# Choosing experts by a mask over all 32, with token parts in natural order and another order of copies, turns and ranks

### Which function is being tuned?

```python
x1 = layer_norm(ALPHA * x + merged @ w_o)
lg = x1 @ w_rg + b_rg                     # 4 groups
g  = top_1(lg); g_w = softmax(lg)[g]
le = x1 @ w_re + b_re                     # 4 groups x 8 experts
e1, e2 = top_2(le[g]); e_w = softmax([le[e1], le[e2]])
y = sum over e in (e1, e2) of g_w * e_w * (silu(x1 @ w_gate[e]) * (x1 @ w_up[e])) @ w_down[e]
x2 = layer_norm(ALPHA * x1 + y)
pe = p @ w_ple                            # "embedding", needs no x1
```

### Which lines change?

The group choice no longer folds the chosen group's eight logits into one row of eight; all logits of other groups are pushed to a very low value by a mask, and both experts are chosen among 32. The exponentials' inputs and the final weights `c1`, `c2` are computed later. `x_part` keeps the natural column order, and the gather's stationary operand is every eighth column. ScalarE takes the copies of the turned `x1` ahead of the high parts, TensorE turns the embeddings before the last tile and adds five idle products, and the rank products run in two steps, the first on `Mt` alone.

```diff
-                nc.scalar.copy(in_groups(x_part[t][:, :]), grouped(x1[:, t, :])).then_inc(high_set, 1)
+                nc.scalar.copy(x_part[t][:, :], x1[:, t, :]).then_inc(high_set, 1)
             norm(1)
             columns(x1T, 0, x1t_ps, x1t_a)
             norm(2)
-            part_high(0)
             act.wait_ge(x1t_ps, 3)
             nc.scalar.copy(x1T[:, 0:4, P:2 * P], four(bank[2], P)).then_inc(x1t_a, 1)
+            columns(x1T, 1, x1t_ps, x1t_a)
             norm(3)
-            columns(x1T, 1, x1t_ps, x1t_a)
-            part_high(1)
-            columns(x1T, 2, x1t_ps, x1t_a)
+            part_high(0)
             for t in range(TILES):
                 act.wait_ge(pt_ps, t + 1)
                 nc.scalar.copy(pT[...], four(bank[t], ROWS[t])[...]).then_inc(pt_out, 1)
-            act.wait_ge(rt_dl, 1)
-            nc.scalar.activation(dl4[:], dl4[:], ACT.Exp).then_inc(rt_exp, 1)
+            columns(x1T, 2, x1t_ps, x1t_a)
+            part_high(1)
             act.wait_ge(rt_ps, 1)
...
+            act.wait_ge(rt_dl, 1)
+            nc.scalar.activation(dl4[:], dl4[:], ACT.Exp).then_inc(rt_exp, 1)
...
+            columns(x1T, 2, x1t_ps, x1t_v)
             dve.wait_ge(stored, 16 * 7)
             part_low(0)
-            columns(x1T, 2, x1t_ps, x1t_v)
-            part_low(1)
...
             first_max(lg, 4, m_g, c4, g_id)
-            V.tensor_tensor(dl4[:], lg, over_last(m_g, 4), ALU.subtract).then_inc(rt_dl, 1)
-            link(V.tensor_tensor(oh4[:], over_tiles(iota32[:, 0:4], 4), over_last(g_id, 4), ALU.is_equal))
-            for t in range(TILES):
-                last = V.tensor_tensor(le_m[:, t, :]..., logits[:, t, 4:36]..., oh4[:, t, :]..., ALU.mult)
-            link(last)
-            for t in range(TILES):
-                last = V.tensor_reduce(le_s[:, t, :], le_m[:, t, :].rearrange("p (g e) -> p e g", g=4), AX.X, ALU.add)
-            link(last)
-            first_max(le_s[:], 8, m1, c8a, i1)
...
-            first_max(lt8[:], 8, m2, c8b, i2)
...
+            link(V.tensor_tensor(off4[:], c4[:], over_last(g_id, 4), ALU.is_gt))
+            link(V.scalar_tensor_tensor(experts_of(le_m), off4[:]..., -3e38, experts_of(logits[:, :, 4:36]), ALU.mult, ALU.add))
             i32 = over_tiles(iota32, 32)
+            first_max(le_m, 32, m1, c32, e1)
+            link(V.tensor_tensor(E1[:], i32, over_last(e1, 32), ALU.is_equal))
+            link(V.scalar_tensor_tensor(le_m, E1[:], -3e38, le_m, ALU.mult, ALU.add))
+            first_max(le_m, 32, m2, c32, e2)
+            link(V.tensor_tensor(E2[:], i32, over_last(e2, 32), ALU.is_equal))
+            V.tensor_tensor(Mt[:], E1[:], E2[:], ALU.add).then_inc(m_hot, 1)
             V.tensor_tensor(GG[:], i32, over_last(e1, 32), ALU.is_gt)
             link(V.tensor_tensor(G2[:], i32, over_last(e2, 32), ALU.is_gt))
-            V.tensor_tensor(Mt[:], E1[:], E2[:], ALU.add).then_inc(m_hot, 1)
             V.tensor_tensor(GG[:], GG[:], G2[:], ALU.add).then_inc(m_hot, 1)
-            dve.wait_ge(rt_exp, 2)
-            ... s_g, c1, c2
+            V.tensor_tensor(dl4[:], lg, over_last(m_g, 4), ALU.subtract).then_inc(rt_dl, 1)
+            V.tensor_tensor(ex[:, :], m2[:, :], m1[:, :], ALU.subtract).then_inc(rt_dl, 1)
...
-            dve.wait_ge(high_set, TILES)
-            last_part_low(0)
+            part_low(1)
             dve.wait_ge(rank_ps, 1)
...
             permutation(0)
+            dve.wait_ge(high_set, TILES)
+            last_part_low(0)
             last_part_low(1).then_inc(low_set, 1)
+            dve.wait_ge(rt_exp, 2)
+            ... s_g, c1, c2
...
                 if t == 2:
+                    turn_embeddings()
+                    idle_products(3)
                     turn_tile(x1, t, x1t_ps, x1_set)
-                    turn_embeddings()
+                    idle_products(2)
...
-            pe.wait_ge(m_hot, 2)
+            pe.wait_ge(m_hot, 1)
...
-            starts(0, True, False)
-            starts(1, False, False)
             ... products of Mt
+            pe.wait_ge(m_hot, 2)
+            starts(0, False)
+            starts(1, False)
-            starts(2, False, True).then_inc(rank_ps, 1)
+            starts(2, True).then_inc(rank_ps, 1)
...
-                    last = mm(gather_bank(j)[:, 0:320], x_part[part][:, P * (j % KD):P * (j % KD + 1)], PT[...], ...)
+                    last = mm(gather_bank(j)[:, 0:320], every_eighth(x_part[part], j % KD), PT[...], ...)
```

More of the change, by code:

```diff
@@ L261, in hybrid_step @@
         logits = tiny(3, 36)
-        c4, c8a, c8b, oh8a, le_s = tiny(3, 4), tiny(3, 8), tiny(3, 8), tiny(3, 8), tiny(3, 8)
-        oh4, dl4, lt8 = tiny(3, 4), tiny(3, 4), tiny(3, 8)
+        c4, c32 = tiny(3, 4), tiny(3, 32)
+        off4, dl4 = tiny(3, 4), tiny(3, 4)
         both = tiny(6, 32)
@@ L269, in hybrid_step @@
         Mt = c_rank = tiny(3, 32)
-        m_g, g_id, s_g, m1, i1, m2, i2, ex, c1, c2, e1, e2 = (tiny(3) for _ in range(12))
+        m_g, g_id, s_g, m1, m2, ex, c1, c2, e1, e2 = (tiny(3) for _ in range(10))
         places = tiny(6)
@@ L352, in unit, with every_eighth @@
             return ring[:, slot, :].rearrange("p (k n) -> p k n", k=k)
[L354 to L360, removed]
+        def every_eighth(v, k):
+            return v.rearrange("p (q k) -> p k q", k=KD)[:, k, :]
         def level(n):
@@ L851, in _ @@
                 r = slice(64 * h, 64 * h + 64)
-                last = nc.scalar.copy(in_groups(x_part[4][r, :])[:, :, r], grouped(x1[r, 2, 0:512]))
+                last = nc.scalar.copy(x_part[4][r, half_of(h)], x1[r, 2, 0:512])
             last.then_inc(high_set, 1)
+            act.wait_ge(rt_dl, 1)
+            nc.scalar.activation(dl4[:], dl4[:], ACT.Exp).then_inc(rt_exp, 1)
             act.wait_ge(rt_dl, 2)
@@ L1276, in part_low @@
                 dve.wait_ge(high_set, t + 1)
-                V.tensor_tensor(in_groups(x_part[2 + t][:, :]), grouped(x1[:, t, :]), in_groups(x_part[t][:, :].bitcast(F32)), ALU.subtract).then_inc(low_set, 1)
+                V.tensor_tensor(x_part[2 + t][:, :], x1[:, t, :], x_part[t][:, :].bitcast(F32), ALU.subtract).then_inc(low_set, 1)
             def last_part_low(h):
                 r, other = slice(64 * h, 64 * h + 64), slice(64 - 64 * h, P - 64 * h)
-                return V.tensor_tensor(in_groups(x_part[4][other, :])[:, :, r], grouped(x1[r, 2, 0:512]), in_groups(x_part[4][r, :].bitcast(F32))[:, :, r], ALU.subtract)
+                return V.tensor_tensor(x_part[4][other, half_of(h)], x1[r, 2, 0:512], x_part[4][r, half_of(h)].bitcast(F32), ALU.subtract)
+            columns(x1T, 2, x1t_ps, x1t_v)
             dve.wait_ge(stored, 16 * 7)
             part_low(0)
-            columns(x1T, 2, x1t_ps, x1t_v)
-            part_low(1)
             def over_last(v, n):
@@ L1310, in _ @@
             first_max(lg, 4, m_g, c4, g_id)
-            V.tensor_tensor(dl4[:], lg, over_last(m_g, 4), ALU.subtract).then_inc(rt_dl, 1)
-            link(V.tensor_tensor(oh4[:], over_tiles(iota32[:, 0:4], 4), over_last(g_id, 4), ALU.is_equal))
-            for t in range(TILES):
-                last = V.tensor_tensor(le_m[:, t, :].rearrange("p (g e) -> p g e", g=4), logits[:, t, 4:36].rearrange("p (g e) -> p g e", g=4),
-                                       oh4[:, t, :].unsqueeze(2).to_broadcast([P, 4, 8]), ALU.mult)
@@ L1316, in _ @@
-            link(last)
-            for t in range(TILES):
-                last = V.tensor_reduce(le_s[:, t, :], le_m[:, t, :].rearrange("p (g e) -> p e g", g=4), AX.X, ALU.add)
-            link(last)
-            first_max(le_s[:], 8, m1, c8a, i1)
-            link(V.tensor_tensor(oh8a[:], over_tiles(iota32[:, 0:8], 8), over_last(i1, 8), ALU.is_equal))
-            link(V.scalar_tensor_tensor(lt8[:], oh8a[:], -3e38, le_s[:], ALU.mult, ALU.add))
-            first_max(lt8[:], 8, m2, c8b, i2)
@@ L1324, in _ @@
-            V.tensor_tensor(ex[:, :], m2[:, :], m1[:, :], ALU.subtract).then_inc(rt_dl, 1)
-            V.scalar_tensor_tensor(e1[:, :], g_id[:, :], 8.0, i1[:, :], ALU.mult, ALU.add)
-            link(V.scalar_tensor_tensor(e2[:, :], g_id[:, :], 8.0, i2[:, :], ALU.mult, ALU.add))
-            i32 = over_tiles(iota32, 32)
-            V.tensor_tensor(E1[:], i32, over_last(e1, 32), ALU.is_equal)
-            V.tensor_tensor(E2[:], i32, over_last(e2, 32), ALU.is_equal)
+            link(V.tensor_tensor(off4[:], c4[:], over_last(g_id, 4), ALU.is_gt))
@@ new lines, in experts_of @@
+            def experts_of(v):
+                return v.rearrange("p t (g e) -> p t g e", g=4)
+            link(V.scalar_tensor_tensor(experts_of(le_m), off4[:].unsqueeze(3).to_broadcast([P, 3, 4, 8]), -3e38, experts_of(logits[:, :, 4:36]), ALU.mult, ALU.add))
+            i32 = over_tiles(iota32, 32)
+            first_max(le_m, 32, m1, c32, e1)
+            link(V.tensor_tensor(E1[:], i32, over_last(e1, 32), ALU.is_equal))
+            link(V.scalar_tensor_tensor(le_m, E1[:], -3e38, le_m, ALU.mult, ALU.add))
@@ L1336, in _ @@
```

(31 more changed lines are left out.)

### What does the profiler show before the change?

One profiled execution on the slowest core, in us unless ns is written; L12 is line 12 of the kernel. 1 busy time (PEld: TensorE's weight loads), 2 busy tenths in 40 slices (PEclk: granted clock), 3 DMA queues, 4 the chain that ended last, 5 costly groups with the idle time before them and its releaser, 6 DMA issues.

```text
span 559.0 us, 9691 instructions
## 1 busy us (share of the span) xinstructions
PE 528.8 (95%) x3681; PEld 383.9 (69%) x3681; DVE 287.3 (51%) x622; ACT 193.3 (35%) x366; POOL 64.8 (12%) x91
## 2 busy tenths in 40 slices
PE   7999989999999999999999999999999899979992
PEld 7999878888899998768655454544444445446771
DVE  3543866564575796775832222222221222378877
ACT  4544654443463361353222111111111121264433
POOL 2000012321442520000000000000000000033010
PEclk9999999999999999969999999999999999989997
DMA  8998356755331970294899999999999999991101
GB/s 272 380 349 265 121 169 201 246 192 174 120 105 53 331 258 21 82 421 173 331 374 402 428 422 422 421 421 421 421 422 422 422 421 420 383 315 44 57 38 56
DMA packets 48794, 153.69 MB, mean 275 GB/s; under 512 B 3376, under 2 KB 28149, under 8 KB 36336
## 3 DMA queue, kind: packets, MB, share of 16 engines
q1 hardware_dynamic: 43778, 138.25, 64.5%
q0 software_dynamic: 3936, 12.60, 6.7%
q10 hardware_dynamic: 1046, 2.37, 1.2%
HBM read 150.43 MB, written 2.90 MB: 274 GB/s over the span
## 4 chain that ended last, share of the span: by engine, by line
PE 73%; DMA 10%; DVE 9%; ACT 2%; issue 2%; POOL 2%; SPq 1%; DVEq 1%; ACTq 0%; POOLq 0%
PE bank L1697 19%; PE bank L2028 17%; DMA ring<-in_w_up_dram 9%; PE bank L2041 7%; PE bank L1640 4%; PE bank L1891 3%; PE bank L2050 2%; PE bank L1967 2%; PE bank L1657 2%; PE bank L2132 2%; PE bank L1936 2%; PE bank L1752 1%; DMA vec<-in_lam_k_dram 1%; PE bank L2034 1%; DVE arena L1230 1%
## 5 line engine op out<-in xcount | busy, mean ns | idle before, releaser
L2028 PE MATMUL bank<-ring,arena 128*64 128x256 f32 x1024 | 128.6, 392 | 5.2 <-DMA ring<-in_w_up_dram 3.7
L2028 PEld LDWEIGHTS bank<-ring,arena 128*64 128x64 f32 x1024 | 70.3, 135 | 59.9 <-issue 24.1
L1391 DVE TENSOR_TENSOR arena<-bank,arena 128x512 f32 x32 | 22.1, 692 | 132.9 <-PE bank L2050 127.0
L1697 PE MATMUL bank<-x_high,w_high 128*128 128x320 f32 x248 | 79.4, 320 | 0.0
L1697 PE MATMUL bank<-x_low,w_high 128*128 128x320 f32 x248 | 76.6, 309 | 0.0
L1697 PE MATMUL bank<-x_high,w_low 128*128 128x320 f32 x248 | 76.5, 308 | 0.0
L2041 PE MATMUL bank<-ring,arena 128*64 128x512 f32 x256 | 61.9, 604 | 0.0
L1005 DVE TENSOR_TENSOR w_low<-ring,w_high 128x1024 fp32r<-128x1024 f32 x32 | 40.1, 1260 | 32.8 <-ACT w_high L645 32.8
L1697 PEld LDWEIGHTS bank<-x_high,w_high 128*128 128x128 f32 x248 | 46.6, 188 | 2.4 <-issue 2.3
L1697 PEld LDWEIGHTS bank<-x_low,w_high 128*128 128x128 f32 x248 | 46.7, 188 | 0.1
L1697 PEld LDWEIGHTS bank<-x_high,w_low 128*128 128x128 f32 x248 | 46.5, 188 | 0.0
(11 more groups left out here) (329 smaller groups left out, 894.0 us busy)
## 6 DMA issues: line engine op xcount, KB each, us to landing
ring<-in_w_gate_dram SPq DMA_DIRECT2D x32, 1024.0 KB, 15.6
ring<-in_w_up_dram SPq DMA_DIRECT2D x32, 1024.0 KB, 17.7
ring<-in_w_down_dram SPq DMA_DIRECT2D x32, 1024.0 KB, 18.2
ring<-in_w_in_dram SPq DMA_DIRECT2D x16, 1024.0 KB, 11.4
arena<-in_cache_k_dram POOLq DMA_DIRECT2D x16, 256.0 KB, 3.6
arena<-in_cache_v_dram POOLq DMA_DIRECT2D x16, 256.0 KB, 3.4
ring<-in_w_o_dram SPq DMA_DIRECT2D x4, 1024.0 KB, 10.6
ring<-in_w_ple_gate_dram SPq DMA_DIRECT2D x4, 1024.0 KB, 16.0
```

The source lines that it names most:

```text
L1391: V.tensor_tensor(YsT[:, :, bass.ds(place, WIN)].rearrange("p (d c) n -> p c d n", d=2), b[:, :].rearrange("p (c d n) -> p c d n", c=4, d= ...
L1697: last = mm(bank[j % 2][:, 0:T], w[:, j % 4, k, :], x[:, k, :], start=(k == n == 0), stop=(k == KD - 1 and n == 2))
L2028: last = mm(b[WIN * f:WIN * (f + 1), 0:256].rearrange("p (s n) -> p s n", s=2), x[:, WIN * k:WIN * (k + 1)], w[:, :, k, f, :], start=(k == ...
```

### What were the times without the change?

| | |
|---|---|
| median of three runs | 560.92 us |
| profiled execution, its own time | 560.71 us |
| span of that execution in the trace | 559.0 us |
| TensorE, VectorE, ScalarE busy | 528.8, 287.3, 193.3 us |
| granted clock, 224 to 234 us, 234 to 244 us | 1.00, 0.68 |
| granted clock, 244 to 250 us, 250 to 256 us | 0.69, 1.00 |
| DMA share, 250 to 256, 256 to 262, 262 to 268, 268 to 274 us | 1.01, 0.22, 0.05, 0.92 |
| DMA share, 320 to 480 us | 1.01 |

### Did it help?

The kernel now needs 0.75% more time.

The changed kernel takes 565.11 us (median of 10 runs, 563.42 to 568.81) against 560.88 us of the kernel before (10 runs beside them): slower by 0.75%, ratio 1.0075, 95% interval 1.0054 to 1.0096. The profiled execution took 564.54 us, its span is 562.9 us.

The account below looks back on a forecast made before the run. Bound: a serial passage on one core, from the output projection's last part to the first expert. Gather start from 255.42 to about 252, less 0.5 us per gather half, leaves about 2.6 us: 558.3 us, range 555.9 to 561.2.

Parts of the forecast that it names:

- the price of the strided weight loads: In the gather: 80 weight loads, 188 ns each, hidden under the matmuls, read every eighth element; 0.5 us allowed per half.
- The way to slower that was named: In the gather: strided loads double, stop hiding, add 2.4 us to each half, giving 563.7 us; chance of slower 0.15.
- The hint: On reads of every eighth element: ScalarE and VectorE take longer over them here; 0.5 us allowed for each gather half.
- The gain ahead of the gather: From logits to gather: logits at about 242 instead of 244.64, gather start from 255.42 to about 252 us.
- one of its reasons: Ahead of the logits: TensorE waits until 237.26 for copies that stand behind a 2.08 us cast of ScalarE.
- The sum: Over the whole change: gather from 255.42 to about 252, less 0.5 us for each half, leaving about 2.6 us.
- a shift of this stage reaches the end: At the weight issue behind the first expert (266.98): DMA engines nearly full afterwards, so its shift reaches the end almost whole.

### Why was the prediction wrong?

The prediction forecast a faster kernel, 558.3 us, and the kernel became slower, 565.11 us against 560.88. The main cause is the stationary operand of the gather (the 80 matmuls that bring the tokens into the order of the experts), read at every eighth float32 column. With neighbouring reads put back and everything else of the change kept, the kernel took 557.73 us, so these reads cost 7.4 us; put alone into the kernel before, they made it 567.91 us, 7.2 us longer. Both of these variants gather other columns than the experts need and measure time alone. The rest of the change is a gain of 3.0 us, which the reads outweigh.

- **The step that failed was the price of the strided weight loads.** They were called hidden under the matmuls, and 0.5 us was allowed for each half of the gather. A load grew from 188 to 337 ns, a matmul's advance from 0.154 to 0.248 us, and the halves from 6.15 and 6.06 us to 9.91 and 9.84: 3.8 us each. Hidden did not mean that there was time to spare: inside the gather of the kernel before, from 255.5 to 261.5 us, weight loads were busy for 5.95 of 6.00 us. The way to slower that was named, loads that double and stop hiding, had the mechanism right; its 2.4 us for each half was too low, and slower was given a chance of 0.15.
- **The hint was named but not carried over.** The prediction noted that ScalarE and VectorE take longer over reads of every eighth element, and put no ratio on it. The cast of a tile took 2.08 us with them in the kernel before and 1.03 without in the changed one, the subtraction 2.03 and 1.22. The page before already has a cast and a subtraction of the same size that read neighbouring columns in groups of 128:

```profile
L645 ACT CAST w_high<-ring 128x1024 fp32r<-128x1024 f32 x32 | 33.0, 1040 | 1.3 <-DMA ring<-in_w_in_dram 1.2
L1005 DVE TENSOR_TENSOR w_low<-ring,w_high 128x1024 fp32r<-128x1024 f32 x32 | 40.1, 1260 | 32.8 <-ACT w_high L645 32.8
```

The ratios are 2.0 and 1.6. Put on the 188 ns load, as an estimate, they would have given 302 to 376 ns, and the 337 measured lies within that.
- **The gain ahead of the gather was forecast well, and one of its reasons was misread.** The gather was to begin 3.4 us sooner, at about 252 us instead of 255.42. Counted from the first weight issue behind the output projection it began after 21.97 us in the profiled run of before and after 17.54 in that of the change, 4.4 us sooner. This pair is a favourable one: two further traces with the work ahead of the gather as before have 20.34 us, two with that of the change 17.53 and 18.98, so that the means differ by 2.9 us, close to the 3.0 us of the repeated runs. In the trace of the change the granted clock held 1.00 from 240 to 246 us, where it had been 0.50 (2.4 GHz instead of 1.2), behind a wait of 1.3 us for ScalarE's copies; the embeddings took 5.35 us instead of 6.91. Part of this depends on a clock that was not up in each run of the same order, as told below. That wait was put down to the 2.08 us cast ahead of the copies. The chain of the kernel before shows another step last, the layer norm's root on ScalarE, which waited for VectorE's variance:

```profile
236.25 0.16 DVE small L1228
...
236.44 0.03 ACT small L817
...
236.55 0.57 ACT arena L825
```

The cast had ended at 235.59 and the copy behind it at 236.07. The new order takes the copies ahead of both, so the forecast did not suffer.
- **The sum was off by a little.** A gather 3.4 us sooner less two halves at 0.5 us leaves 2.4 us and not the 2.6 that was subtracted; beside the 7.4 us this is nothing.
- **That a shift of this stage reaches the end was right, and it held for the loss too.** With the second half alone read from neighbouring columns the kernel took 561.62 us: the first half is worth 3.9 us and the second 3.5. The second half lies amid the first experts and holds back the weights' next slots; the DMA share from 290 to 300 us fell from 0.85 to 0.54, and the transfers, at 1.01 from 320 to 480 us in both kernels, had little left to catch up with.
- **The other half of the exchange was worth less than it cost.** Writing the parts (the high and low part into which `x1` is split for the gather) in natural order saves the regrouping by ScalarE and VectorE. With regrouped parts and the rest of the change the kernel took 559.89 us, ratio 0.998 to before (0.9965 to 0.9995). So the regrouping costs 2.2 us in this order, and leaving it to the weight loads costs 7.4.

How the load grows with the spacing is shown by a variant that read at four of them. Weight loads at a spacing of 1, 2, 4 and 8 float32 columns took 188, 193, 329 and 338 ns: little changes at 8 bytes, and most of the price is there at 16. Why the step lies there no run shows; only float32 was read, so that bytes and elements cannot be told apart. The Trainium skill, "SBUF — State Buffer", section "Door 1: The DMA port swizzle", says that SBUF has lines of 16 bytes and that at least two accesses to a line are needed for full bandwidth. The trace agrees: the load stays near 190 ns while two elements share 16 bytes and jumps to 329 when each has its own. The same section gives four float32 elements as the distance for which a stride is free; read as a spacing of four the measurement differs, 329 ns against 188, and the measurement decides.

What stays open: why the profiled run of the change was already 1.8 us behind at 18 us of the trace, and why the clock of the changed stage differed from run to run. In the two traces that began latest (the change, and the variant with neighbouring reads in the second half alone) the granted clock from 8 to 20 us was 0.86 and the first 24 input products took 5.28 and 5.21 us, in the others 1.00 and 3.71 to 3.76. The comparisons above rest on repeated runs and not on that point.

### What carries over to other kernels?

This layout change moved the strided access and did not remove it: ask which engine reads with the stride afterwards, how often, and whether that engine is on the chain. Here eight regrouping operations on VectorE and ScalarE, partly off the chain, were exchanged for 80 weight loads on TensorE, nearly all on it. Before a stationary operand is read with a stride, look how much of the stretch its weight loads already fill (here 5.95 of 6.00 us) and price the lengthened load by a ratio that the same profile holds for such reads. A spacing of two float32 columns cost the load next to nothing here, 193 ns for 188.

### What did the runs show that was not expected?

- **A strided weight load has a step.** 193 ns at every second float32 column and 329 at every fourth; beyond it, twice the distance adds only 9 ns.
- **The same order of work, idle products (matmuls whose result nobody uses) included, held the clock up in some runs and not in others.** In four runs with the changed order the granted clock from 240 to 246 us was 1.00 (the change), 1.00 (neighbouring reads in the second half), 0.76 (neighbouring reads throughout) and 0.82 (regrouped parts, whose casts and subtractions are longer). In the third of these the chain shows what that costs:

```profile
239.44 1.53 PE bank L1653 x6
240.98 0.85 PE bank L1601 x4
241.83 0.85 PE bank L1653 x4
242.68 1.15 PE bank L1917 x16
```

The idle products and the turn (transposition) of the last tile take 1.53 + 0.85 + 0.85 = 3.23 us, where the changed kernel's trace has 0.86 + 0.44 + 0.45 = 1.75. TensorE was busy without a gap from 234 to 240 us in both. This is 1.5 us of the gain ahead of the gather that comes in one execution and not in the next, and a share of the spread of a kernel's runs may lie in it. Of the ten runs of the changed kernel the three with a mean granted clock of 0.993 took 563.42 to 563.79 us, the two with 0.985 and 0.983 took 568.81 and 566.86; in which stretch the clock fell these figures do not tell.
